# One 512-token projection a tile all through a pair of heads, and the value product with V stationary, in an eight-core hybrid attention backbone

## The diff under test

The gate's projection now has the weights stationary and 512 tokens moving, so the gate comes out transposed, channels on partitions. It is a unit of `main`, at i%4 = 2, and the other twelve 512-token units of the next pair are spread over the remaining tiles up to the last. The value product has `V` stationary (64 columns) and the probabilities moving (128 columns); the two heads write the halves of the partitions in turn, and the output is transposed as it is needed. So the transposes `u`, ScalarE's copy and GpSimd's `product` go. The reciprocals, which lie along partitions, are brought into that layout by a new unit `r`: VectorE splits them into two bf16 parts (`rdb`), and PE multiplies each, broadcast to 64 columns, by the identity. VectorE then multiplies gate by this (`SG`), and the value product by that, into `UT`. Of the weights of pair p+2, `k`, `q` and `v` are loaded one at a time, at tiles 4, 8 and 12 of pair p; all eight chunks of `w_out` at the start of pair 7.

The core of the diff:

```diff
+    def na_slots(l, p):
+
+        big = [(kind, p + 1, b) for kind in "kqv" for b in range(1, len(blocks))] if p + 1 < NP else []
+        slots = []
+        for i in range(len(na_tiles(l))):
+            if i % 4 == 2 and i < 16:
+                slots.append([("g", p, i // 4)])
+            else:
+                slots.append([big.pop(0)] if big and (i or not need(l)) else [])
+        if p + 1 < NP:
+            slots[0] = [("k", p + 1, 0)] + ([("q", p + 1, 0)] if need(l) else []) + slots[0]
+            slots[-1].append(("v", p + 1, 0))
+        if need(l):
+            slots[-1].append(("g", p, 4))
...
-                extra.setdefault(end + 1, []).append(("u", p, g))
+                extra.setdefault(end, []).insert(0, ("r", p, g))
...
+            elif kind == "r":
+                pe.wait_ge(v_rd, l, p, b, 2)
+                for i in range(len(na_groups(l)[b])):
+                    for part in range(2):
+                        for hp in range(2):
+                            ins = e.matmul(ps_u[hp * 64:hp * 64 + 64, i * 128:(i + 1) * 128],
+                                           lhsT=rdb[:, part, 2 * i + hp:2 * i + hp + 1].to_broadcast([128, 64]), rhs=identb[:, :],
+                                           start=part == 0, stop=part == 1)
...
-                            ins = e.matmul(ps[6][:, o:o + 64], lhsT=PT[0:m, 3 * hp + (n - 1) % 3, c * 128:(c + 1) * 128],
-                                           rhs=V[p % 2][0:m, v, hp * 64:hp * 64 + 64], start=c == 0, stop=c == len(chunks) - 1)
+                            ins = e.matmul(ps[6][hp * 64:hp * 64 + 64, o:o + 128], lhsT=V[p % 2][0:m, v, hp * 64:hp * 64 + 64],
+                                           rhs=PT[0:m, 3 * hp + (n - 1) % 3, c * 128:(c + 1) * 128], start=c == 0, stop=c == len(chunks) - 1)
...
+            e.tensor_tensor(out=SG[:, gg % 2, 0:n], in0=ps[bank["r", p, g]][:, 0:n], in1=SG[:, gg % 2, 0:n], op=ALU.mult).then_inc(*v_rb(l, p, g))
...
+            e.tensor_tensor(out=UT[:, p, a:a + n], in0=ps[6][:, 0:n], in1=SG[:, gg % 2, 0:n], op=ALU.mult).then_inc(*v_o(l, p, g))
```

More of the change, by code:

```diff
@@ L692, in na_unit_free @@
                 pe.wait_ge(v_g, l, *unit[1:])
-            elif kind == "u":
-                pe.wait_ge(a_u, l, *unit[1:])
+            elif kind == "r":
+                pe.wait_ge(v_rb, l, *unit[1:])
             elif kind == "col":
@@ L715, in na @@
             pe.wait_ge(a_prj, l, *first[-1])
-            for n in range(-1, N + 3):
+            for n in range(-1, N + 1):
                 if n + 1 < N:
@@ L729, in na @@
                                 ins.then_inc(*p_s(l, n + 1, hp))
-                if n in main:
-                    na_unit_free(l, before.get(main[n]))
-                    na_unit(l, main[n], ps[bank[main[n]]])
+                for unit in main.get(n, []):
+                    na_unit_free(l, before.get(unit))
+                    na_unit(l, unit, ps[bank[unit]])
+                for unit in extra.get(n, []):
+                    if unit[0] == "r":
+                        na_unit_free(l, before.get(unit))
+                        na_unit(l, unit, ps[bank[unit]])
                 if 0 <= n - 1 < N:
@@ L934, in na_unit @@
                 e.activation(out=th[:, 0:n], in_=ps_u[:, 0:n], func=AF.Tanh, scale=0.5).then_inc(*a_prj(l, *unit))
-            elif kind == "u":
-                tiles = na_groups(l)[unit[2]]
-                n = 128 * len(tiles)
-                act.wait_ge(p_u, l, *unit[1:])
-                e.activation(out=UT[:, unit[1], tiles[0] * 128:tiles[0] * 128 + n], in_=ps_u[:, 0:256].bitcast(BF16)[:, 0:n],
-                             func=AF.Copy).then_inc(*a_u(l, *unit[1:]))
             elif kind == "row":
@@ L962, in na @@
                                      bias=nm[:, (n + 1) % T, hp:hp + 1], accum_out=den[:, (n + 1) % T, hp:hp + 1]).then_inc(*a_e(l, n + 1, hp))
-                    if hp == 0 and n in main:
-                        na_unit(l, main[n], ps[bank[main[n]]])
+                    if hp == 0:
+                        for unit in main.get(n, []):
+                            na_unit(l, unit, ps[bank[unit]])
                 for unit in extra.get(n, []):
@@ L1220, in na @@
             stored(l - 1)
-            for n in range(-1, N + 3):
+            for n in range(-1, N + 1):
+                for unit in extra.get(n, []):
+                    if unit[0] == "r":
+                        na_den(l, *unit[1:])
                 if n + 1 < N:
@@ L1474, in na @@
                         wout_chunks(l, range(5, 8))
-                    product(l, p, g)
         def wout_chunks(l, ks):
@@ L1597, in na @@
                 for i in range(T):
-                    if i == 2 and 1 <= p < NP - 1:
+                    if i in (2, 7) and 1 <= p < NP - 1:
                         sp.wait_ge(v_m, l, p * T - 1, 1)
-                        tables(l, p + 1)
+                        tables(l, p + 1, [i // 7])
                     n = p * T + i
@@ L1612, in na, with tables @@
                             ada(unit[1] + 2)
-        def tables(l, p):
-            for hp in range(2):
+        def tables(l, p, heads=range(2)):
+            for hp in heads:
                 i = 2 * (p % 2) + hp
```

154 lines of the change are left out of this document (74 added, 80 removed).

## The program it belongs to

```python
q, k, v, g = jnp.split(h_lat @ w_in, 4, axis=-1)
s_loc = jnp.einsum('bhqd,bhqkd->bhqk', q_r, k_g) + bias      # 8 rows x 16 columns of keys
s_ctx = jnp.einsum('bhqd,bhcd->bhqc', q_r, kc)               # 256 context keys
p = softmax(concat[s_loc, s_ctx])
o = p[..., :kh * kw] @ v_g + p[..., kh * kw:] @ vc
y = (from_heads(o) * silu(g)) @ w_out
```

## Baseline

| what | value |
|---|---|
| median of 3 runs (lowest, highest) | 2788.47 us (2770.37, 2842.15) |
| the profiled execution, its own time | 2777.22 us |
| its span on the slowest core (core 6; the eight: 2740.1 to 2775.7) | 2775.7 us |
| busy over the span: PE, DVE, ACT, POOL | 2098.1, 1645.4, 1467.8, 1026.5 us |
| chain that ended last: PE, DVE, DMA, issue | 33%, 17%, 17%, 14% |
| largest piece of that chain | DMA arena<-arena (the transposing transfers) 12% |
| mean granted PE clock of core 6 | 0.863 of 2.4 GHz |

### Profiler output for the unedited kernel

The page is one execution under the profiler, slowest core; times in us unless marked ns, Lnnn a source line. Parts: engine busy times, 40 slices in busy tenths (PEclk is TensorE's granted clock), DMA queues, the critical chain, the costliest instruction groups (busy, mean ns, idle before and its releaser), DMA issues.

```text
span 2775.7 us, 61408 instructions; the slowest of 8 cores (2740.1 to 2775.7 us)
## 1 busy us (share of the span) xinstructions
PE 2098.1 (76%) x19536; PEld 1436.9 (52%) x19536; DVE 1645.4 (59%) x3620; ACT 1467.8 (53%) x3202; POOL 1026.5 (37%) x963
## 2 busy tenths in 40 slices
PE   6778888676877878875777787787768888787674
PEld 5456556433555555554344565665335555555531
DVE  2445556578455556565694455565784666565566
ACT  3446566534456556554444565665344556555532
POOL 1345556558010100011584366556580011111148
PEclk9888888888989989986898898888889999898777
DMA  9534453454788889888744443434537989888954
GB/s 295 130 90 92 96 113 73 95 153 150 153 149 151 145 151 160 153 133 119 171 160 121 109 93 97 99 87 96 159 144 156 157 139 147 135 141 136 134 140 158
DMA packets 631226, 373.11 MB, mean 134 GB/s; under 512 B 563136, under 2 KB 563456, under 8 KB 630912
## 3 DMA queue, kind: packets, MB, share of 16 engines
q1 hardware_dynamic: 606480, 326.96, 53.7%
q0 software_dynamic: 22848, 37.96, 9.2%
q10 hardware_dynamic: 1584, 4.29, 0.5%
HBM read 219.32 MB, written 36.70 MB: 92 GB/s over the span
## 4 chain that ended last, share of the span: by engine, by line
PE 33%; DVE 17%; DMA 17%; issue 14%; ACT 7%; POOL 6%; SPq 5%; DVEq 1%; ACTq 0%; POOLq 0%
DMA arena<-arena 12%; PE psum L667 6%; PE psum L659 6%; PE psum L571 4%; DVE t L1232 3%; PE psum L578 3%; PE psum L742 3%; DMA xt<-xt 2%; PE psum L727 2%; DVE xt L1272 2%; DVE bst L1275 2%; ACT arena L961 2%; DVE t L1237 2%; PE psum L769 2%; POOL xt L1353 2%
## 5 line engine op out<-in xcount | busy, mean ns | idle before, releaser
L961 ACT ACTIVATE arena<-t,nm 128x832 bf16<-128x832 f32 (+1 forms) x544 | 512.7, 943 | 407.8 <-DVE nm L1232 174.3
L1232 DVE CUSTOM_DVE_ANT_0 t<-psum,arena 128x832 f32<-128x832 f32 x416 | 391.9, 975 | 170.9 <-PE psum L727 161.0
L1495 POOL TENSOR_TENSOR arena<-arena 128x512 bf16<-128x512 f32 (+1 forms) x72 | 86.7, 1204 | 1034.4 <-DVE arena L1208 1025.8
L742 PE MATMUL psum<-arena 128*128 128x64 bf16 (+1 forms) x3520 | 230.4, 202 | 145.4 <-DMA arena<-arena 143.6
L578 PE MATMUL psum<-arena,hT 128*128 128x256 bf16 x2304 | 306.9, 296 | 24.5 <-DVE lnb L1095 21.0
L769 PE MATMUL psum<-arena,UT 128*128 128x512 bf16 x1120 | 268.6, 400 | 46.9 <-DMA UT<-arena 23.6
L667 PE MATMUL psum<-arena,hT 128*128 128x128 bf16 x4480 | 302.7, 231 | 0.0
L742 PEld LDWEIGHTS psum<-arena 128*128 128x128 bf16 (+1 forms) x3520 | 180.2, 102 | 231.3 <-issue 179.0
L659 PE MATMUL psum<-hT,arena 128*128 128x512 bf16 (+1 forms) x1216 | 290.3, 389 | 0.0
L667 PEld LDWEIGHTS psum<-arena,hT 128*128 128x128 bf16 x4480 | 278.1, 104 | 16.2 <-issue 7.0
L578 PEld LDWEIGHTS psum<-arena,hT 128*128 128x128 bf16 x2304 | 237.6, 105 | 79.5 <-issue 32.5
(11 more groups left out here) (133 smaller groups left out, 3664.7 us busy)
## 6 DMA issues: line engine op xcount, KB each, us to landing
adaW<-ada_w SPq DMA_DIRECT2D x81, 512.0 KB, 4.4
xs<-arena SPq DMA_DIRECT2D x54, 512.0 KB, 2.9
arena<-natab SPq DMA_DIRECT2D x32, 640.0 KB, 7.4
xt<-xs SPq DMA_DIRECT2D x35, 512.0 KB, 4.1
lnb<-rope SPq DMA_DIRECT2D x32, 512.0 KB, 4.9
xt<-xt SPq DMA_DIRECT2D x128, 128.0 KB, 3.9
arena<-na_w_in POOLq DMA_DIRECT2D x64, 256.0 KB, 6.2
arena<-arena SPq DMA_TRANSPOSE x624, 3.9
```

The costliest lines, as they stand in the source:

```text
L742: ins = e.matmul(ps[6][:, o:o + 64], lhsT=PT[0:m, 3 * hp + (n - 1) % 3, c * 128:(c + 1) * 128], rhs=V[p % 2][0:m, v, hp * 64:hp * 64 + 64] ...
L961: e.activation(out=E[:, 2 * hp + (n + 1) % 2, 0:cols], in_=Sx[:, hp, 0:cols], func=AF.Exp, scale=-1.0, bias=nm[:, (n + 1) % T, hp:hp + 1], ...
L1232: e.tensor_tensor_reduce(out=Sx[:, hp, c0:c0 + m], in0=S[hp][:, c0:c0 + m], in1=tab[:, 2 * (p % 2) + hp, tc:tc + m], scale=-1.0, scalar=3. ...
```

## Timing with the edit

Faster: a run takes 3.2% less time than it did.

The changed kernel took 2686.6 us (median of four runs, 2684.3 to 2687.7) against 2767.2 to 2788.5 for the kernel before on the same chip (three runs). The ratio is 0.968, 95% interval 0.963 to 0.973: faster by 3.2%, 90.2 us between the two profiled executions (2777.2 and 2687.0). The forecast was 2650, 128 us under the profiled 2777.2. Slow runs, in which the cores of one die mostly showed a lower granted clock, are left out of every ratio here, among them one of the kernel before at 2842.2 us.

A forecast was written before the change was run, and what follows sets the result against it. VectorE was to set the pace: pairs of 67.6 us against 79.0 in layer 1, 61.7 against 70.0 in layer 3. With seven pairs each -80 and -58, eighth pairs +14, ends -4: -128 from 2777.2, about 2650; range 2595 to 2725.

The forecast's parts named there:

- Loads at the pair's end: Three weight loads issued together make the value product wait 6.7 us a pair; issued apart, 0.6 each, 1.8 a pair.
- 3.11 for the tables: Value product's wait behind the bias table loads, 3.11 us, kept as 3.1 a pair in the sum.
- Quiet tiles: Tiles where PE runs back to back, four in 15.53 us before; scores-to-scores distance of 3.0 to 3.6 us expected.
- the layer's end: From VectorE's last product to the output projection 2.6 us before; 2 of these go in each layer.
- Value product: Its 14 matmuls, the heads in different column halves, fall from 0.81 to 0.45 us, 1.44 less a group.
- halves in turn: Rival, 13%: column halves do not overlap, value product stays 0.81 us, PE the bound again, 2677 us in all.
- The pace: VectorE sets the pace at 13.7 us a group, 3.43 a tile; PE needs 3.1, transfers allow 3.07.
- later landings: Rival, 12%: at a quicker pace transposes land after 5.1 us instead of 3.9; a tile takes 3.67, in all 2704 us.
- The gate: Pushing a group's fifth unit into the pair's last tiles takes 1.89 us from a quiet group; its tanh costs about 0.9.
- Modulation loads: Layer 1 only: some three loads a pair of 512 KB each, put at 1.5 us a pair.
- Eighth pairs: All eight `w_out` chunks issued at the last pair's start put 7 us (0 to 13) on each eighth pair.
- The clock: Rival, 5%: thinner PE work drops the granted clock to 0.68 in all pairs, making the kernel slower, 2861 us.

The follow-up runs named there:

- loads left out: Changed kernel, from the third pair on, with 127 of 128 parts of projection weight and bias table loads left out: ratio 0.949.
- full rows: Changed kernel with the value product's last chunk on all 128 rows instead of the 64 that hold keys: ratio 0.970.
- three buffers and a later value product: Changed kernel with value product, normaliser and output one tile later, four buffers of transposed probabilities and three of probabilities a head: 2606 us, ratio 0.938.

## Looking back

### Why the prediction missed by 37 us

The total came out between 2595 and 2725 and on the right side; the forecast's pace did not hold. PE's idle time did not move ahead of the scores, as the prediction wanted to see: it stands ahead of the value product, 8.0 us a pair of layer 1 against 2.8.

- **Loads at the pair's end.** Right in kind, and near in size: of 6.7 us a pair 1.8 were to stay; PE's wait there went from 6.1 to 1.3 when the weights, and the tables with them, were set apart. What replaces it was put at 0.6 a load and 3.1 for the tables, 4.9 a pair; loads left out are worth 3.5 and 4.8. The 3.11 for the tables was one place on one core, counted seven times for six issues; the mean of a pair is 1.9 (second to sixth pair, eight cores).
- **Quiet tiles.** 3.23 us, in the 3.0 to 3.6 forecast; `r` 0.47 (0.46 forecast); one tanh wait 0.94 (0.9); the layer's end as forecast.
- **Value product.** Halves do work side by side: 3 to 4 ns apart. The size was off, 0.63 instead of 0.45. The step "a matmul costs 0.81/14 = 58 ns ... if side by side, half of that" took a mean over two kinds of steps: before, ten steps of 28 to 39 ns, and four of 125 to 133, into each head's 64-row chunk and out of it. Side by side the kinds are 52 to 77 ns a pair of matmuls, and 149 and 170 to 173 into the chunk and out of it: one chunk of the two is saved, no more. (With full rows the step out of the value product is still 149 to 152, so most of that one is not the chunk's.) Nor would halves in turn have stayed at 0.81: they take 1.24, as 128 columns move in 56 ns where 64 took 28 to 39. In work a pair it is 12.5 to 11.6 us, not 6 us less. Hidden anyway: 5.5 us more of work cost 0.9.
- **The pace**, the step that failed: "VectorE sets the pace", since transfers "allow a tile of 3.07". That used a landing of 3.9 us for all tiles. With no load under way it is 2.9; beside two it is 5.3, both heads' landings are late and PE waits, 8.0 us a pair of layer 1, against 2.8 for VectorE. The rival "later landings" had this mechanism, but as one longer landing for all tiles (71.5 and 65.6). With three buffers and a later value product, which take most of it away, the pairs are 64.9 and 57.4. Set beside the sum, PE works 60.6 us a pair of layer 1 where about 56 was forecast, waits 8.0 for transfers where the terms for loads come to 6.4, and 2.8 for VectorE where that leaves 5.2; in layer 3 54.1 for 51.7, 6.0 for 4.9 and 3.0 for 5.1 (second to sixth pair). The misses in work and in waits for VectorE go opposite ways, so that 62.5 lies near the forecast's 61.7 is in part luck.
- **The gate.** Its arithmetic stood in the pace sum as one term among several; moving the units is worth 9.6 and 10.5 us a pair, more than anything else.
- **Modulation loads**, 1.5 a pair. With all other loads out, layer 1 is 9.6 us longer than layer 3, of which the forecast explained 5.9 (two context tiles 4.4, these 1.5). The value product's waits behind these loads are 4.5 a pair there (second to sixth pair), three times the term. Layer 1 issues 24 of them in its seven pairs, layer 3 six.
- **Eighth pairs.** +4.2 and +7.3, for +7 each.
- **Where the rest went.** 79.0 and 70.0 were the slowest core's; the mean of eight cores before was 78.4 and 68.5. In means the pairs gave 7 times 7.6 and 6.0, 95 us, where 138 was forecast; on the slowest cores 100. Of the 43, that start is 15, layer 1 is 22 (70.8 for 67.6 a pair), which the modulation loads' 3 us a pair would nearly cover, and layer 3 is 6 (62.5 for 61.7).
- **The clock** did not fall, as the rival had it, but rose: from 0.896 to 0.963 in the second to sixth pair of layer 1. The forecast left it as it was. Within a pair it falls behind long waits, as behind the one that ends at 898.16. What the rise is worth in a pair's time was not tried alone.

### What to carry to other kernels

A mean landing time says little about a pipeline with two or three buffers; ask how late the worst landing is, behind which load, and give the stage that uses it one more tile and each buffer ahead of it one more copy, down to the one that waits last. Split a mean per instruction into its kinds before halving it. And look at what stands in one queue behind a late landing: moving a unit ahead of it was worth more than making the work shorter.

### What the runs showed that was not expected

The DMA share of the profile reached 1.10 in a pair, so 0.98 did not mean full engines. A transposing transfer landed 2.9 us after its issue with no load under way and 6.6 beside three or more. A step from matmuls of 128 rows to matmuls of 64 cost 0.10 us of PE, about two 128-column matmuls in turn. Two column halves started 3 to 4 ns apart, and a pair of 128-column matmuls mostly took 52 to 53 ns.
